# Half-size groups of picks, and the first unit's routing chain reordered, in a hybrid decoder with product-key experts

### What does this kernel compute?

```python
def peer(h, w_q, sub_keys, u_tab, v_tab):
    ...
    qry = (xt @ w_q).reshape(t, PEER_HEADS, 2, PEER_HALF)
    scores = jnp.einsum('thpd,pkd->thpk', qry, sub_keys).astype(jnp.float32)
    top_s, top_i = lax.top_k(scores, PEER_TOPK)
    cand = top_s[:, :, 0, :, None] + top_s[:, :, 1, None, :]
    best_s, best_c = lax.top_k(cand.reshape(t, PEER_HEADS, PEER_TOPK * PEER_TOPK), PEER_TOPK)
    i1 = jnp.take_along_axis(top_i[:, :, 0], best_c // PEER_TOPK, axis=-1)
    i2 = jnp.take_along_axis(top_i[:, :, 1], best_c % PEER_TOPK, axis=-1)
    experts = i1 * PEER_N_KEYS + i2
    gates = jax.nn.softmax(best_s, axis=-1).astype(h.dtype)
    ...
    def block(inp):
        xb, eb, gb = inp
        act = jax.nn.gelu(jnp.einsum('td,thkd->thk', xb, u_tab[eb]), approximate=False)
        return jnp.einsum('thk,thkd->td', gb * act, v_tab[eb])
```

### What was edited?

GROUP goes from 4 to 2, so there are 64 groups in a unit; the split between TensorE and VectorE over each pair of groups is as it was over one, and the stages of mixer and route come after every second group. In unit 0 head 0's queries, transposes and scores come ahead of head 1's; the first eight of head 0's picks are named before its second eight are sought; the state's matmuls move from the mixer to the end of the route; the position mixing and the transposes behind it stand at other places among the output projection's halves, in both blocks of layer 0. The identity's load moves from GpSimd's queue to the head of SyncE's. The declaration of the new semaphore `first_set` is left out below.

```diff
 QP = PICKS // QUARTERS
-GROUP = 4
+GROUP = 2
 GROUPS = PICKS // GROUP
 ROWS = 10
-ALL = 2 * GROUPS
+ALL = 2 * PICKS
 RING = 6
...
     return 4 if routes_at(u, g) else 3
-TE_PICKS = [te_picks_of(u, g) for u in range(UNITS) for g in range(GROUPS)]
+TE_PICKS = [te_picks_of(u, g // 2) // 2 if g % 2 else -(-te_picks_of(u, g // 2) // 2)
+            for u in range(UNITS) for g in range(GROUPS)]
 TE_BEFORE = [sum(TE_PICKS[:i]) for i in range(UNITS * GROUPS + 1)]
 VE_BEFORE = [i * GROUP - n for i, n in enumerate(TE_BEFORE)]
...
                      "in2", "in3", "ret_o0", "ret_o1"]
-            if block_of(u) == 0:
-                names += ["st0", "st1"]
-            names += ["in0", "in1", "yT2", "yT3", "out0", "mix0", "mix1", "out1", "yT0", "yT1"]
+            names += ["in0", "in1", "yT2", "yT3", "mix0", "mix1", "out0", "out1", "yT0", "yT1"]
         else:
...
         if u == 0:
-            names += ["fT0", "q0", "q1", "fT1", "qT0", "qT1", "sc0", "sc1",
-                      "q2", "qT2", "q3", "sc2", "qT3", "q4", "sc3", "qT4", "sc4"]
+            names += ["fT0", "q0", "fT1", "qT0", "sc0", "q1", "qT1", "sc1",
+                      "q2", "qT2", "q3", "sc2", "qT3", "q4", "sc3", "qT4", "sc4", "st0", "st1"]
         else:
...
             group_of_picks(u, g)
-            rest.run(g)
-            after.run(g)
+            if g % 2:
+                rest.run(g // 2)
+                after.run(g // 2)
         rest.run(ALL)
...
         def _(sp):
+            sp.dma_start(ident[:], a["c_ident"]).then_inc(ident_landed, 16)
             sp.dma_start(x[:, 0, :], a["x"][0:P, :]).then_inc(x_landed[0], 16)
...
         def _(pool):
-            pool.dma_start(ident[:], a["c_ident"]).then_inc(ident_landed, 16)
             pool.dma_start(rope_ret[:], a["c_rope_ret"]).then_inc(rope_landed, 16)
...
                     for i, (h0, _) in enumerate(steps_of(u)):
-                        if p == h0 * TOPK:
+                        if p == h0 * TOPK + (8 if u == 0 and i == 0 else 0):
                             pool.wait_ge(experts_set, STEPS_BEFORE[u] + i + 1)
+                    if u == 0 and p == 0:
+                        pool.wait_ge(first_set, 1)
                     pick = u * PICKS + p
...
                 wait_evac(pe, u, "in6", "in7", "ret_s")
                 pe.wait_ge(decayed_set, u + 1)
+                if b == 1:
+                    wait_evac(pe, 0, "st0", "st1")
                 for i in range(2):
                     bank = fill(u, f"ret_o{i}")
                     for j in range(2):
...
                     last.then_inc(full_of(u, f"ret_o{i}"), 1)
-                if b == 0:
-                    for i in range(2):
-                        bank = fill(u, f"st{i}")
-                        for j in range(2):
-                            r = 2 * i + j
-                            last = nc.tensor.matmul(bank[:, j * RV:(j + 1) * RV], decayed[:, r * P:(r + 1) * P],
-                                                    ret_v[:, r * RV:(r + 1) * RV], start=True, stop=True)
-                        last.then_inc(full_of(u, f"st{i}"), 1)
                 yield 8
...
                     transposes(u, f"yT{i}", y[i // 2][:, i % 2 * 512:(i % 2 + 1) * 512], 4)
-                out0 = fill(u, "out0")
-                wait_evac(pe, u, "yT2", "yT3")
-                project_part(out0, yT, KD, 2 * KD, KD, KD - 1).then_inc(out_halves, 1)
-                yield 13
                 pe.wait_ge(ws_masked, 1)
...
                     last.then_inc(full_of(u, f"mix{i}"), 1)
+                out0 = fill(u, "out0")
+                wait_evac(pe, u, "yT2", "yT3")
+                project_part(out0, yT, KD, 2 * KD, KD, KD - 1).then_inc(out_halves, 1)
+                yield 14
                 out1 = fill(u, "out1")
-                project_part(out1, yT, KD, 2 * KD, KD, KD - 1).then_inc(out_halves, 1)
-                yield 15
+                project_part(out1, yT, KD, KD + KD // 2, KD, KD - 1)
                 wait_evac(pe, u, "mix0", "mix1")
                 for i in (0, 1):
                     transposes(u, f"yT{i}", y[i // 2][:, i % 2 * 512:(i % 2 + 1) * 512], 4)
+                project_part(out1, yT, KD + KD // 2, 2 * KD, KD, KD - 1).then_inc(out_halves, 1)
+                yield 15
                 wait_evac(pe, u, "yT0", "yT1")
...
                     wait_evac(pe, u, "fT0")
-                    w = next_chunk()
-                    for i in range(2):
-                        head_queries(i, 0, KD // 2, w)
+                    w0 = next_chunk()
+                    head_queries(0, 0, KD // 2, w0)
                     wait_evac(pe, u, "out1")
                     transpose_x(u, "fT1", 1)
-                    w = next_chunk()
+                    w1 = next_chunk()
                     wait_evac(pe, u, "fT1")
-                    for i in range(2):
-                        head_queries(i, KD // 2, KD, w).then_inc(full_of(u, f"q{i}"), 1)
+                    head_queries(0, KD // 2, KD, w1).then_inc(full_of(u, "q0"), 1)
                     pe.wait_ge(late_landed, 16 * len(late))
-                    for i in range(2):
-                        query_transposes(i)
-                    for i in range(2):
-                        scores(i)
+                    query_transposes(0)
+                    scores(0)
+                    head_queries(1, 0, KD // 2, w0)
+                    head_queries(1, KD // 2, KD, w1).then_inc(full_of(u, "q1"), 1)
+                    query_transposes(1)
+                    scores(1)
                     queries(2)
...
                     scores(4)
+                    for i in range(2):
+                        bank = fill(u, f"st{i}")
+                        for j in range(2):
+                            r = 2 * i + j
+                            last = nc.tensor.matmul(bank[:, j * RV:(j + 1) * RV], decayed[:, r * P:(r + 1) * P],
+                                                    ret_v[:, r * RV:(r + 1) * RV], start=True, stop=True)
+                        last.then_inc(full_of(u, f"st{i}"), 1)
                 else:
...
                     evacuate(u, f"ret_o{i}", half(ret_o, i))
-                if block_of(u) == 0:
-                    for i in range(2):
-                        evacuate(u, f"st{i}", half(state, i))
                 yield 9
...
                         queries(i)
-                    for i in range(2):
                         query_transposes(i)
-                    for i in range(2):
                         scores(i)
...
                     scores(4)
+                    for i in range(2):
+                        evacuate(u, f"st{i}", half(state, i))
                 else:
...
                         scale_blocks(u, f"yT{i}", yT[1][:, (i - 2) * 512:(i - 1) * 512], G_RET + 4 * (i - 2))
-                yield 14
+                yield 13
                 wait_evac(dve, u, "in0", "in1")
...
-            def best16(values, rest, out_v, out_i):
+            def best8(values, out_v, out_i, lo):
                 n = values.shape[1]
                 for j in range(n):
-                    last = nc.vector.max(out_v[:, j, 0:8], values[:, j, :])
+                    last = nc.vector.max(out_v[:, j, lo:lo + 8], values[:, j, :])
                 step_done(last)
                 for j in range(n):
-                    nc.vector.max_index(out_i[:, j, 0:8], out_v[:, j, 0:8], values[:, j, :])
-                for j in range(n):
+                    last = nc.vector.max_index(out_i[:, j, lo:lo + 8], out_v[:, j, lo:lo + 8], values[:, j, :])
+                return last
+            def without_best8(values, rest, out_v):
+                for j in range(values.shape[1]):
                     last = nc.vector.match_replace(rest[:, j, :], out_v[:, j, 0:8], values[:, j, :], LOWEST)
                 step_done(last)
-                for j in range(n):
-                    last = nc.vector.max(out_v[:, j, 8:16], rest[:, j, :])
-                step_done(last)
-                for j in range(n):
-                    last = nc.vector.max_index(out_i[:, j, 8:16], out_v[:, j, 8:16], rest[:, j, :])
-                step_done(last)
+            def best16(values, rest, out_v, out_i):
+                best8(values, out_v, out_i, 0)
+                without_best8(values, rest, out_v)
+                step_done(best8(rest[:, 0:values.shape[1], :], out_v, out_i, 8))
...
                         best_pairs(u, i)
-                        name_experts(u, i)
+                        name_experts(u, i, 8 if i == 0 else 0)
                         if i == 0:
...
                                                   pair[:, :, 0, :].unsqueeze(3).broadcast_to([P, n, TOPK, TOPK]),
                                                   pair[:, :, 1, :].unsqueeze(2).broadcast_to([P, n, TOPK, TOPK]), ALU.add))
                 cand_rest = qry[:, h0 * 2 * P:h1 * 2 * P].rearrange("p (m k) -> p m k", m=n)
-                best16(pairs, cand_rest, best_v, best_i)
+                if u == 0 and i == 0:
```

(27 more changed lines are left out.)

### What did one profiled run look like?

The page is one execution under the profiler, slowest core; times in us unless marked ns, Lnnn a source line. Parts: engine busy times, 40 slices in busy tenths (PEclk is TensorE's granted clock), DMA queues, the critical chain, the costliest instruction groups (busy, mean ns, idle before and its releaser), DMA issues. The chain is left out here.

```text
span 1631.6 us, 11102 instructions
## 1 busy us (share of the span) xinstructions
PE 1294.7 (79%) x3212; PEld 596.0 (37%) x3212; DVE 1089.6 (67%) x2496; ACT 335.4 (21%) x843; POOL 631.9 (39%) x529
## 2 busy tenths in 40 slices
PE   7998989676887695878798786888799676767766
PEld 3444434232343242443344242434344232322222
DVE  1117856795657695768647695777658696868665
ACT  0203222211212122131221122232222121122111
POOL 1002323243434544434343444434344445545551
PEclk9999999798898897999899897999899888989888
DMA  9966999999999999999999999999999999999995
GB/s 377 421 267 283 405 421 422 420 388 422 421 420 422 421 412 419 420 422 405 419 422 420 417 411 419 421 419 401 422 417 388 422 422 422 421 421 416 421 421 216
DMA packets 92060, 658.56 MB, mean 404 GB/s; under 512 B 10496, under 2 KB 10512, under 8 KB 13664
## 3 DMA queue, kind: packets, MB, share of 16 engines
q0 software_dynamic: 74432, 538.82, 79.9%
q1 hardware_dynamic: 17568, 119.04, 17.8%
HBM read 656.77 MB, written 1.05 MB: 403 GB/s over the span
## 5 line engine op out<-in xcount | busy, mean ns | idle before, releaser
L774 PE MATMUL moe<-rows,diag 128*128 128x512 f32 x1628 | 841.1, 674 | 312.5 <-ACT diag L1005 312.5
L427 POOL DMA_INDIRECT rows<-in_peer_uv,experts x512 | 624.5, 1220 | 957.5 <-PE moe L774 564.8
L1366 DVE CUSTOM_DVE_ANT_0 rows<-rows,h 128x1024 f32<-128x1024 f32 x512 | 615.9, 1224 | 376.2 <-DMA rows<-in_peer_uv,experts 374.0
L774 PEld LDWEIGHTS moe<-rows,diag 128*128 128x128 f32 x1628 | 341.6, 215 | 787.4 <-issue 406.7
L470 PE MATMUL ring<-w_ring,work 128*128 128x512 f32 x544 | 239.3, 593 | 3.7 <-ACT work L804 2.0
L998 ACT ACTIVATE gelus<-dots 128x4 f32<-128x4 f32 x128 | 26.3, 206 | 973.9 <-DVE dots L1366 973.9
L1005 ACT ACTIVATE diag<-ident,pick_w 128x128 f32<-128x128 f32 x407 | 132.9, 391 | 128.3 <-DVE pick_w L1377 128.3
L470 PEld LDWEIGHTS ring<-w_ring,work 128*128 128x128 f32 x544 | 102.3, 190 | 127.3 <-issue 126.2
L1347 DVE SCALAR_TENSOR_TENSOR x<-rows,pick_w,x 128x1024 f32<-128x1024 f32 x105 | 134.5, 1281 | 0.5
L470 PE MATMUL ring<-rows,work 128*128 128x512 f32 x208 | 92.8, 601 | 4.5 <-DMA rows<-in_hy_w_in 2.6
L470 PEld LDWEIGHTS ring<-rows,work 128*128 128x128 f32 x208 | 39.4, 193 | 52.0 <-issue 49.4
(11 more groups left out here) (129 smaller groups left out, 633.1 us busy)
## 6 DMA issues: line engine op xcount, KB each, us to landing
w_ring<-in_hy_w_in SPq DMA_DIRECT2D x25, 1024.0 KB, 10.3
w_ring<-in_peer_w_q SPq DMA_DIRECT2D x24, 1024.0 KB, 11.8
rows<-in_hy_w_in SPq DMA_DIRECT2D x15, 1024.0 KB, 26.6
w_ring<-in_hy_w_out SPq DMA_DIRECT2D x11, 1024.0 KB, 13.7
rows<-in_peer_w_q SPq DMA_DIRECT2D x8, 1024.0 KB, 6.2
rows<-in_peer_uv,experts POOLq DMA_INDIRECT x512, 12.5
w_ring<-in_mla_w_out SPq DMA_DIRECT2D x8, 1024.0 KB, 12.8
w_ring<-in_mla_w_down SPq DMA_DIRECT2D x8, 704.0 KB, 11.0
```

Source lines behind the costliest of these rows:

```text
L427: pool.indirect_dma_start(rows[:, slot, :], None, a["peer_uv"], bass.IndirectOffsetOnAxis(experts[:, u % 2, p:p + 1], 0)).then_inc(rows_la ...
L774: last = nc.tensor.matmul(moe[:, c * BANK:(c + 1) * BANK], diag[:, group % 2, k, :], rows[:, slot, D + c * BANK:D + (c + 1) * BANK], start ...
L1366: last = nc.vector.tensor_tensor_reduce(out=rows[:, slot, 0:D], in0=rows[:, slot, 0:D], in1=h[:], scale=1.0, scalar=0.0, op0=ALU.mult, op1 ...
```

### What were the times without the change?

| What | Value |
| --- | --- |
| time of the profiled execution | 1633.37 us (median of the runs 1632.06 us) |
| span | 1631.6 us |
| PE, DVE, ACT, POOL busy | 79%, 67%, 21%, 39% |
| DMA | 658.56 MB, mean 404 GB/s over the span |
| of it software_dynamic (the gathers above all) | 538.82 MB, 79.9% of 16 engines' span |
| L774 PE, the picks' matmuls, x1628 | 841.1 us, mean 674 ns |
| L1366 DVE, the dot products, x512 | 615.9 us busy, 376.2 us idle before, 374.0 of it for rows |
| L1347 DVE, picks added by VectorE, x105 | 134.5 us, mean 1281 ns |
| L427 POOL, the gathers, x512 | 12.5 us median from issue to landing |

### What was predicted before the run?

The prediction took the gathers to bound the kernel, with time won only where the DMA engines stand still: 1632 less 5 (start), 3.6 (end) and 1 us (dips) gives 1622.5 us, range 1612 to 1632 us.

### Did it help?

The kernel needs nearly the same time, 0.29% less.

The changed kernel takes 1627.09 us (median of 10 executions, 1625.66 to 1629.34). The kernel before, on the same chips, takes 1632.09 us (10 executions, 1629.24 to 1634.61). The ratio is 0.9971, with a 95% interval of 0.9963 to 0.9979: faster by 0.3%. The profiled executions took 1626.38 and 1633.37 us, so the two traces lie 7.0 us apart where the medians lie 5.0 apart.

What follows compares the result with a forecast made beforehand.

Steps and rivals of the forecast that it cites:

- an earlier first gather: At the start, ahead of the first gather: 7.5 us earlier, of which 5 us counted as kept in the time.
- a shorter end: After the last row: one TensorE pick of 1.8 us left where six matmuls took 5.42 us, saving about 3.6 us.
- filled dips: Mid-run: slots that come free earlier fill small dips in DMA work, such as one to 408 GB/s, about 1 us.
- the gathers bound the kernel: Whole run: DMA engines full from the first gather on, so time is won only where they stand still.
- the first gather would come 7.5 us earlier: First unit, up to head 0's experts: shorter work ahead of the first gather, in sum 7.5 us.
- the identity's load moved: At the start: the identity's earlier load, counted as nothing.
- the state's matmuls: Ahead of the first gather: four matmuls of the state leave the chain, about 1 us.
- the waits around the position mixing: Ahead of the first gather: the wait around the mixing goes, about 1 us.
- Naming eight picks first: Head 0's naming: leaves out two passes of 0.42 us and halves six such, about 2.2 us.
- 5 us of it would be kept: Eleventh gather, issued at 164.53 us: smaller groups and the shorter chain move it forward by about 5 us.
- counter-case: VectorE while routing: 128 more turns add 64 us; a fifth reaching the slots gives 1636 us; slower had chance 0.10.

### Why the prediction had the direction right and the size wrong

The prediction was 1622.5 us, 9.6 us faster, and the kernel is 5.0 us faster. The measured 1627.09 us lies inside its range of 1612 to 1632 us, but the gain is about half the one forecast. The prediction added up 5 us from an earlier first gather, 3.6 us from a shorter end and 1 us from filled dips. In the profiled executions, which lie 7.0 us apart, the three were 3.2, 4.2 and -0.4 us; the 2.0 us by which the traces lie further apart than the medians cannot be put down to any of them.

**What the gain is.** The largest part is the end of the run, where smaller groups leave one pick on TensorE behind the last row and not three. In the profiled executions the time from the last row's dot product to the end fell from 15.7 to 11.5 us, 4.2 of their 7.0 us. It was 11.5 to 12.5 us in all six kernels traced with groups of two, and 15.7 and 17.4 us in the two with groups of four. With the smaller groups alone the kernel took 1630.14 us against 1632.35 us; its end was 12.5 us long and its last row came 0.3 us later than before, so in that trace the end was all of the gain. The other part, 2.8 us, is that the last row is there earlier. By the traces it comes from the reordered chain of the first unit, since the smaller groups alone did not have it, and the chain alone, with groups of four, had its last row 4.2 us earlier. But that kernel took 1633.18 us, no gain (ratio 1.0003). So the two halves do not add up: together they gain 5.0 us, apart 2.2 and none. Why the chain brings a gain only with the smaller groups is not settled; 1.7 us of it were seen in the chain's trace, at the end, where three picks on TensorE at a low granted clock took 7.11 us and not 5.42, and its traced execution lies 2.3 us under its median.

**That the gathers bound the kernel** was right. The bytes ran at 421 GB/s over most of the run in both.

**That the first gather would come 7.5 us earlier** was nearly right: it came 9.4 us earlier, at 131.40 for 140.84 us, but 0.9 us of that cannot be put down to the change. The first weights' matmul began at 9.20 for 10.09 us, but it began anywhere from 8.81 to 10.62 us in the kernels with the identity's load moved, and at 9.23 us with the smaller groups alone, which leave it where it was. Of that move, which the prediction counted as nothing, no effect is seen. The other 8.5 us are the chain. Up to the first queries it won 4.0 us, where the prediction had 2: the state's matmuls gave 1.7 us for about 1, and the waits around the position mixing about 2.3 us for about 1. From the queries on it won 4.6 us, where the prediction had 5.5. Naming eight picks first was priced at 2.2 us, with passes of half the width at half of 0.42 us; they took 0.29 us, and with all of head 0's picks named at once this stretch was 1.8 us longer.

**That 5 us of it would be kept** is the step that failed. The prediction saw that ten slots hold 25 us of gathers, and said that smaller groups and the shorter chain would move the eleventh gather forward by about 5 us. It moved by 1.3 us, from 164.53 to 163.26 us. A smaller group makes its two dot products ready sooner (at 149.9 us), but their gelu stands in ScalarE's order behind the last heads' scores, which wait for TensorE's projections, and behind the state's evacuations that the change put there. VectorE stood 8.88 us for it, the gelu came at 158.54 for 159.58 us, and the DMA engines stood still from 160 to 165 us (share 0.04), where they had been busy before the change (1.02). Of 8.7 us that they were ahead at 160 us, 3.2 were left at 170 us. With the first two picks put into ScalarE's and TensorE's wait for the last queries, the eleventh gather came at 156.34 us and that hole was gone (share 1.00), so the cause of the hole is shown. The kernel then took 1625.77 us, only 1.3 us less than the change, with intervals that overlap: its DMA engines were 2.5 us further than the change's at 200 us, its rows 1.6 us up to 1184 us and 0.6 us at the end, and why so little of it lasts is not settled. With all of head 0's picks named at once the time was the same within the intervals (1628.07 us).

**That smaller groups fill dips, about 1 us**, failed too, in a way that hides in the sum. By 542 us smaller groups alone were 4.1 us ahead: from 280 to 380 us, for one, their bytes ran at 421 GB/s and not 408. At 930 us they were 3.0 us ahead, at 1184 us 2.7, and at 1450 us level with the kernel before. The changed kernel too fell back, from 5.7 us ahead to 4.2, 4.1 and 2.6 at the same places. From 840 to 1560 us it moved 413 GB/s, the kernel before 417. By the traces, one execution each, the halved lookahead is the larger part of this. With eight picks kept in the buffers between VectorE, ScalarE and TensorE, as before the change, and not four, ScalarE's waits for TensorE went from 6.3 to 3.7 us, the bytes ran at 416 GB/s, and 1.4 us were given back where the change gives back 2.9. The chain alone, whose groups of four also keep eight, gave back 0.8 us. The time with the deeper buffers was 1625.86 us, 1.2 us less, with intervals that overlap, so what it is worth in time is not settled. It isn't TensorE's clock: matmuls of zeros in its idle places held the granted clock at 1.00 where it had been 0.51, the kernel gave back 3.0 us all the same, and it took 1627.37 us. The prediction's counter-case, 128 more turns that cost VectorE 64 us, did not come: VectorE's busy time rose by 19.5 us, 1089.6 to 1109.1, and its wait for rows fell by 56 us with no harm to the time.

**That the end saves 3.6 us** was right, with 4.2 us in the trace. What the end takes goes by TensorE's granted clock there: 12.4 to 12.5 us were left in three of the kernels with groups of two, where it was low, and 11.5 us in the other three; with groups of four it is 17.4 and 15.7 us.

### What carries over to other kernels?

Where transfers bound a kernel and run through a ring of slots, an earlier first transfer is worth only as much as the first slot's return moves with it; look for the transfer that first needs a slot back, and read on each in-order engine what stands ahead of the work that frees it. A smaller group shortens the drain at the end by what no longer follows the last arrival, which is read from one timeline. But it also halves what a double buffer holds. Keeping the depth in items, not in groups, halved here what the traces show as given back (1.4 for 2.9 us). And a pick or a tile at which two kernels are compared has to be one that both wait for, or the order of the work is read as progress.

### What did the runs show of the hardware?

**The sixteen DMA engines do not finish together, and rows count by the last.** At the end of the changed kernel the histogram of DMA, 40 slices from 1598 to 1618 us, shows:

```profile
DMA  9999999999999989833110000000000000000000
GB/s 442 393 442 410 426 426 410 426 442 393 426 442 393 475 360 426 344 147 147 49 49 33 16 33 33 16 33 16 33 0 0 0 0 0 0 0 0 0 0 0
```

From about 1608 us only 16 to 49 GB/s run, where one sixteenth of 421 is 26; yet the dot products of the last rows still start 2.5 us apart, the last at 1613.10 us. So one or two engines are behind and the others have run out, and a dip in the mean share need not delay a row: behind the dip at 1428 us (share 0.83) the dot products that waited for rows started at 1432.29, 1434.89 and 1437.24 us, hardly further apart than elsewhere, and the lead over the kernel before, 2.5 us at 1389 us, was 2.6 us at 1450 us. The last engine is further behind with groups of two, whose gathers are 17.3 to 17.5 us in flight. One window, of the kernel before (last row at 1615.89 us) and then of the changed one (1613.10 us):

```profile
1607.00:1608.00 1.00, 0.00 (x0) 0.00 (x0) 1.00 (x3) 0.20 (x1) 0.00 (x0) 1.00 1.01 426
```

```profile
1607.00:1608.00 1.00, 1.00 (x4) 0.51 (x3) 0.00 (x0) 0.00 (x0) 0.00 (x0) 1.00 0.24 98
```

From the first full microsecond with a share under 0.5 to the last row's dot product it is 4.9 and 4.7 us in the two kernels with groups of four, and 6.1 to 9.1 us in the six with groups of two. With the smaller groups alone the share fell 2 us earlier than in the kernel before, and the last row came 0.3 us later. So part of what smaller groups win in the mean share does not reach the rows; that the longer queue makes the spread is likely, and no run here isolates it. Progress is better read from the rows' arrivals. The Trainium skill says in "DMA: Bandwidth & Descriptors", section "Why a DMA increments its semaphore by 16 and not by 1", that the engines of one transfer finish independently and each adds its own count. The trace's slow end agrees.

**TensorE's granted clock was 0.50 of full speed after a short idle time.** In the changed kernel the engine stood 3.74 us before 1423.65 us, and the granted clock was 0.50 from 1424 to 1428 us, that is 1.2 GHz, and 1.00, that is 2.4 GHz, from 1430 us. The records of a pick's matmuls start 0.85 us apart at the one and 0.43 us at the other. The Trainium skill, "TensorE: Matmul & The Clock Gate", section "What's actually happening", says that the throttled state is the default and activity releases it. The trace agrees: 0.50 after the idle time, 1.00 once the engine had been busy again. With four matmuls of zeros added at seven idle places the clock was 1.00 in this window, and the kernel was no faster (1627.37 us for 1627.09): the gathers bound it, and not TensorE.
